# Respacing the cached-attention units of a decoder step on eight cores

**Profiler page.** How to read it: one execution, slowest core, us unless ns; L and a number is a source line. 1 busy time by engine, 2 the same in 40 slices (tenths; PEclk the granted TensorE clock), 3 DMA queues, 4 the chain that set the end, 5 groups by cost and what they waited for, 6 DMA issues and landing times.

```text
span 2058.9 us, 33059 instructions; the slowest of 8 cores (1990.5 to 2058.9 us)
## 1 busy us (share of the span) xinstructions
PE 1924.8 (93%) x12474; PEld 1119.9 (54%) x12474; DVE 799.2 (39%) x1349; ACT 366.5 (18%) x679; POOL 152.1 (7%) x176
## 2 busy tenths in 40 slices
PE   4789899987878999999999999999999999999997
PEld 2344454654544566666446565655656556565653
DVE  2546656644424622223243414234142341423126
ACT  2422121321222522222043000000000000000013
POOL 0000100110111010000000000000000000000000
PEclk9999999999989999999999999999999999999999
DMA  7853766996776386467867997877967556544404
GB/s 199 168 90 73 139 136 144 219 195 133 121 122 90 45 134 98 77 119 117 236 82 148 165 184 123 168 128 135 184 112 121 78 78 83 79 72 61 77 5 165
DMA packets 218970, 252.28 MB, mean 123 GB/s; under 512 B 8944, under 2 KB 190896, under 8 KB 214788
## 3 DMA queue, kind: packets, MB, share of 16 engines
q0 software_dynamic: 193216, 137.77, 49.3%
q1 hardware_dynamic: 22973, 66.01, 9.8%
q10 hardware_dynamic: 2616, 46.28, 7.8%
HBM read 365.16 MB, written 58.67 MB: 206 GB/s over the span
## 4 chain that ended last, share of the span: by engine, by line
PE 86%; DMA 5%; DVE 3%; issue 2%; ACT 2%; SPq 1%; ACTq 1%; DVEq 0%; POOL 0%; POOLq 0%
PE ps L202 86%; SPq L223 1%; DMA aW<-w_in 1%; DMA aU<-aubb 1%; DMA aq<-aqlow 1%; DMA ardb<-dnd 1%; DVE auP L202 1%; ACTq L223 0%; DMA atab<-tab 0%; DVE ahb L202 0%; ACT ahb L202 0%; DMA dnd<-aden 0%; DVE axacc L202 0%; ACT L202 0%; ACT ajunk L202 0%
## 5 line engine op out<-in xcount | busy, mean ns | idle before, releaser
L202 PE MATMUL ps<-amixT,aHW 128*128 128x352 bf16 x4224 | 632.0, 313 | 0.0
L202 PEld LDWEIGHTS ps<-amixT,aHW 128*128 128x128 bf16 x4224 | 412.9, 98 | 218.2 <-issue 0.2
L202 PE MATMUL ps<-ahT,aW 128*128 128x352 bf16 x2304 | 372.1, 321 | 1.8 <-DVE aubb L202 1.0
L202 PE MATMUL ps<-aHW,aaq 128*128 128x512 bf16 (+1 forms) x1584 | 318.2, 380 | 1.4 <-DVE aaq L202 0.4
L202 PEld LDWEIGHTS ps<-ahT,aW 128*128 128x128 bf16 x2304 | 228.2, 100 | 128.2 <-issue 3.8
L202 PE MATMUL ps<-aW,ahT 128*128 128x512 bf16 (+1 forms) x1296 | 283.4, 390 | 7.9 <-DMA aW<-w_in 4.8
L202 DVE TENSOR_TENSOR aaq<-ps,asgb 128x352 bf16<-128x352 f32 x132 | 69.3, 525 | 553.8 <-PE ps L202 553.8
L202 DVE TENSOR_TENSOR axacc<-ps,axacc 128x512 f32<-128x512 f32 x320 | 220.2, 691 | 66.1 <-PE ps L202 34.7
L202 PEld LDWEIGHTS ps<-aHW,aaq 128*128 128x128 bf16 (+1 forms) x1584 | 140.8, 98 | 176.4 <-issue 11.4
L202 PEld LDWEIGHTS ps<-aW,ahT 128*128 128x128 bf16 (+1 forms) x1296 | 133.9, 112 | 135.9 <-issue 25.5
L202 ACT ACTIVATE asgb<-ps 128x352 f32<-128x352 f32 x132 | 61.2, 464 | 819.8 <-PE ps L202 819.7
(11 more groups left out here) (156 smaller groups left out, 1088.9 us busy)
## 6 DMA issues: line engine op xcount, KB each, us to landing
aW<-w_in POOLq DMA_DIRECT2D x40, 1024.0 KB, 13.2
aHW<-w_gate POOLq DMA_DIRECT2D x22, 1024.0 KB, 11.0
aHW<-w_up POOLq DMA_DIRECT2D x22, 1024.0 KB, 17.4
aHW<-w_down POOLq DMA_DIRECT2D x22, 1024.0 KB, 13.6
aKr<-ck SPq DMA_DIRECT2D x36, 512.0 KB, 6.3
aVb<-cv POOLq DMA_DIRECT2D x36, 256.0 KB, 5.8
axb<-xown SPq DMA_DIRECT2D x8, 1024.0 KB, 8.7
axacc<-xown SPq DMA_DIRECT2D x8, 1024.0 KB, 14.4
```

Source lines behind the costliest of these rows:

```text
L202: self.q[eng].append(lambda e: getattr(e, meth)(*a, **kw).then_inc(s, 1))
```

**Starting point.**

| | us |
|---|---|
| the profiled execution, device time | 2060.45 |
| its span, core 0 (slowest) | 2058.9 |
| cores 2, 4, 6 | 2051.0, 2048.2, 2048.6 |
| cores 1, 3, 5, 7 | 1991.4, 1991.4, 1993.9, 1990.5 |
| TensorE busy, core 0 | 1924.8 (93%) |
| VectorE busy, core 0 | 799.2 (39%) |
| granted TensorE clock, core 0, mean | 0.976 |

**Reference program.**

```python
h = rms_norm(x, g_mix)
z = h @ w_in                       # glu | q | k | v | gate_conv | gate_attn
u = glu[..., :D_CONV] * jax.nn.sigmoid(glu[..., D_CONV:])
conv_out, new_conv = conv_branch(u, u_past, ...)       # 31 taps, layer norm, silu, w_pw
o_att, new_k, new_v = attend(q, k, v)  # 3 groups (window, dilation), 4 heads each, mixed
x = x + (gate_conv * conv_out + gate_attn * (o_att @ w_o_att)) @ w_out
x = x + (silu(hf @ w_gate) * (hf @ w_up)) @ w_down     # hf = rms_norm(x, g_ffn)
...
# attend for the sample rows, per group:
s = jnp.einsum('bthd,btjhd->bthj', q, kg) * ATT_SCALE  # 129 cached or new keys
p = jnp.exp(s - m)
o = jnp.einsum('bthj,btjhd->bthd', p, vg) / den[..., None]
```

**Change tried.** No K or V unit stands in the same slot as `snew` any more, and the first K unit of the first group comes one block later. What follows Exp on VectorE runs at the start of the next call of `kunits`. The accumulator in bank 7 is cleared in the first key pass. The four `prompt_norm` calls stand behind the units of one slot of the first `glu` phase, two of them in the middle of it and two at its end, and the two `U4` buffers change places on even cores.

```diff
-    U4 = [v3(ab(P + u4o + 2064 * i, 2064, 'U4'), 4) for i in range(2)]
+    U4 = [v3(ab(P + u4o + 2064 * (i if H else 1 - i), 2064, 'U4'), 4) for i in range(2)]
...
         def exps(g):
             S.op('act', lambda e: e.activation(out=PcA[:, g, :], in_=ScA[:, g, :], func=AF.Exp, scale=SCALE))
             S.op('act', lambda e: e.activation(out=PnA[:, g, :], in_=SnA[:, g, :], func=AF.Exp, scale=SCALE))
+            more.append(lambda: exps_rest(g))
+
+        def exps_rest(g):
             if g == 0:
                 p4 = v3(PcA[:, 0, :], 32)
...
+        more = []
+
         def kunits(n, banks):
+            while more:
+                more.pop()()
             for _ in range(n):
...
-                if vs['mm'] == 0:
-                    S.op('dve', lambda e: e.memset(zb, 0.0))
-                    S.op('pe', lambda e: e.matmul(PS[7][:, 0:128], lhsT=identb, rhs=zb, start=True, stop=False))
...
                 setup_rest()
+                S.op('dve', lambda e: e.memset(zb, 0.0))
...
-                if g == 0 and i < 5:
+                if g == 0 and i < 6:
+                    if i == 1:
+                        S.op('pe', lambda e: e.matmul(PS[7][:, 0:128], lhsT=identb, rhs=zb, start=True, stop=False))
                     if i == 3:
                         snew(0)
                     return
...
         def slot_q(g, n):
             def f(j):
+                if j == 6:
+                    snew(g)
+                    return
                 kunits(n[j % 2], (4, 5, 6))
                 vunits()
-                if j == 6:
-                    snew(g)
             return f
...
             if (ph, ti, n4) != (0, 1, 0):
                 kunits(1, (6,))
+            if (ph, ti, n4) == (0, 2, 0):
+                prompt_norm(2)
+                prompt_norm(3)
...
-        pn = [0]
-
         def slot(ph, ti, n4):
-            if (ph, ti, n4) in ((0, 1, 1), (0, 2, 0)):
-                for _ in range(3 if n4 else 1):
-                    prompt_norm(pn[0])
-                    pn[0] += 1
             kunits(1, (6,))
+            if (ph, ti, n4) == (0, 2, 0):
+                prompt_norm(0)
+                prompt_norm(1)
             vunits()
```

**Outcome.** Change in run time: -0.63%.

The time goes from 2057.71 to 2043.04 us (medians of five runs each); the ratio is 0.9937, 95% interval 0.9911 to 0.9963, so 0.6% faster. All comparisons here use undisturbed runs; in one profile of an experiment, core 4's clock was lower throughout, and that core is left out there.

What follows compares the result with a forecast made beforehand. On the even cores' first 700 us, TensorE was taken as the limit between short waits. Waits removed, faster matmuls and added cost, 3.9 + 2.9 + 2 + 5 + 5 - 2, gave 17 us off 2060: 2043 us, range 2030 to 2060.

Steps and rivals of the forecast that it cites:

- The two waits vanish, 3.9 and 2.9 us, and each gives 1.7 us of slow matmuls back: TensorE's waits for the cleared accumulator, 3.9 us, and the split new query rows, 2.9, vanish; 1.7 us of slow matmuls each.
- Behind the units, about 5 of the 6.4 us at the denominators are saved, and 1.7 more of slow matmuls: At the denominators, VectorE holds TensorE's unit; moving them behind the units saves about 5 of 6.4 us, plus 1.7.
- Of the wait of 5.2 us behind the last Exp, 2 are saved: TensorE's 5.2 us wait behind the last group's Exp shrinks by only 2, since a copy held ScalarE until 527.3.
- mostly hidden: Three units moving into the convolution stage cost VectorE 1.4 us each, but mostly without lengthening the time.
- The third group's first unit meets the scratch buffer in use, 2 us: In the third group, the first unit behind the new rows uses a scratch buffer still being copied, costing about 2 us.
- Three late units find their keys behind convolution copies, and the time becomes 2069: Strongest way to a slower end: three new 7.0 us waits with 1.7 of slow matmuls each, 26 us; no separate chance.

**Why the prediction was right in its time and wrong in its terms.**

The forecast was 2043 us within 2030 to 2060, and 2043.04 was measured. That they agree so closely is luck. The sum was 17 us off the 2060 of one execution; the medians differ by 14.7 us, from 2057.7. And about half of the 17 us did not come, while the attention passes gave more than was put down for them.

The main cause: on every even core the three attention passes, from the transposed sample rows to the first matmul of the convolution input, became shorter by 9 to 11 us, 332.6 to 322.6 in the mean of the four. That is 10 of the 11.2 us that these cores gained up to the end of the convolution stage. TensorE no longer waits there for the cleared accumulator (3.9 us on core 0) nor for the copy of the split query rows (2.9 us); of the 10 us, 5.6 are idle time, about 1.3, by an estimate, are K and V units that now run later, and the remaining 3 or so are left for the higher clock in the blocks behind the waits (on core 0, 16 matmuls in 3.62 us where they took 5.30). With the early clear and the later first unit alone the median span of the even cores was 2045.5 us, against 2051.6 before and 2038.7 after the whole change: about half of the gain (a third by the ratio of times, 0.9981 against 0.9937). The other half came when either the VectorE work behind Exp was put off to the next K units (2038.9 us) or the units were kept out of the slots of the new rows (2036.8 us).

- *The two waits vanish, 3.9 and 2.9 us, and each gives 1.7 us of slow matmuls back.* Right. The sum for the later first unit is 4.6, and its stretch, up to the first group's scores, became 4.1 us shorter; for the clear it is 5.6, and its stretch, up to the second group's scores, became 5.9 us shorter. But of this 5.9 the two parts alone brought only about 3, since on core 0 a wait behind the second group's new rows grew from 2.7 to 4.2 us beside them and another of 1.3 us (for num) moved into the stretch. The rest came with one of the other two parts.
- *Behind the units, about 5 of the 6.4 us at the denominators are saved, and 1.7 more of slow matmuls.* This step failed. VectorE's multiplication by the reciprocal denominators was moved behind the units. In company with the other parts that is worth nothing visible: with the denominators put back the even cores took 2038.1 us, with them moved 2038.7. The prediction read one wait off one engine and did not ask which transfer would be the next to be late. The denominators come by four broadcasts (one row copied to all 128 partitions) of 512 KB through the same queue as the keys, and with the denominators out of the way VectorE reached the next unit before its keys did: TensorE stood 11.9 us on core 0 where it had stood 6.4. With three of the four broadcasts left out that wait fell to 4.9, and the even cores to 2032.4 us. Moved alone, the denominators gained 5.4 us on the even cores. On core 0 TensorE then waited 9.6 us for the convolution's past rows, and its longest wait at a K unit behind them fell from 7.0 to 3.1.
- *Of the wait of 5.2 us behind the last Exp, 2 are saved.* That wait is gone, but the whole stretch from the third transpose of the convolution's past rows to the sums of the layer norm takes 143.7 us in the mean, before and after. The term was 2 us and measured none there. The three units that move into the convolution stage were put down as mostly hidden, and they are not: TensorE waits 3.1 us for one of them on each even core, in the place of the 5.2. From the third such transpose to the fourth it takes 13.1 us after, against 9.6 before; with the denominators moved alone it was 9.6 as well, with the early clear and the later first unit alone 13.1. That putting off the work behind Exp helps in the attention passes was not in the sum at all: added to those two parts, it shortened them from 326.9 to 323.5 us.
- *The third group's first unit meets the scratch buffer in use, 2 us.* The wait is there: on core 0 VectorE's half of that unit waits 4.5 us until the new query rows are copied out of the buffer (aq<-aqlow), and TensorE's wait behind it (for aqb, which ScalarE makes after it) went from 3.25 to 4.67 us, 1.4 more. The stretch that holds it became only 0.2 us longer, since on core 0 a wait of 1.6 us before it is gone; one of 1.3 us appeared in the stretch ahead.
- *Three late units find their keys behind convolution copies, and the time becomes 2069.* The rival was near the truth in kind: a key block was late, and TensorE waited 11.9 us on core 0, but behind the denominators' broadcasts and at an earlier unit. It took the place of an old wait instead of adding a whole one. Of the three late units one is waited for, 3.1 us, because VectorE is late, and not its keys.

So the sum of 17 us lost 8.7 of its terms, 5 and 1.7 at the denominators and 2 at Exp. What it had for the attention passes, 3.9, 2.9 and two times 1.7 less the 2 at the scratch buffer, makes 8.2, and 10 came, 1.3 of it work that only moved. How much the whole change gained is known no better than this: the profiled pair shows 11.2 us up to the end of the convolution stage, the median spans 12.9, the medians of the slowest core 14.7, and the interval of the ratio reaches from 7.6 to 18.3 us (0.0037 and 0.0089 of 2057.7).

**What to carry to other kernels.**

When a wait of an in-order engine ends on a transfer, list the transfers that the next instructions need and when each lands; if the next one is late by as much, moving the first wait only passes it on. What helped here was to issue fewer bytes ahead of the late transfer (2032.4 us against 2038.7). A wait for work that could be done much earlier, such as a clear that merely stands behind other work, is the safer one to take out, and even here other waits grew beside it. Work that moves out of one stage has to be looked up where it arrives: the unit that was to be hidden cost 3.1 us. Parts of a change need not add: test each beside the others, and not only alone.

**What was not expected of the hardware.**

A 512 KB block of keys, with a median landing time of 6.3 us over the kernel before, took 21.6 us on core 0 behind the four broadcasts and 12.7 behind one. The stretch up to the first scores took 47.8, 46.1, 44.5 or 42.9 us on different cores and kernels, in steps of 1.6 to 1.7 us. That is the difference between 5.30 and 3.62 us for one block of 16 matmuls of 512 columns: such a block loses the higher clock for part of its length (5.30 is less than twice 3.62) or not at all. The length of the wait just ahead does not decide which: on core 0 the same wait of 1.83 us for a K unit, some 300 us into the span, was followed by 5.30 us before and by 3.61 after. What decides it is not shown. Behind the long wait for the keys in the changed kernel the granted clock of core 0 was 0.50 from 450 to 460 us, in the views of stretches and in the timeline so:

```profile
450.00:460.00 10.00, 3.74 (x14) 1.91 (x15) 3.65 (x4) 0.73 (x3) 0.00 (x0) 0.50 0.81 215
```

```profile
457.05 4.36 PE L202 MATMUL ps<-ahT,aW 128*128 128x352 bf16 x16
...
461.67 2.55 PE L202 MATMUL ps<-ahT,aW 128*128 128x352 bf16 x16
```

The first block after the wait took 4.36 us, the next 2.55. The Trainium skill, "TensorE: Matmul & The Clock Gate", Part 1, names the two levels, 1.2 and 2.4 GHz; the granted clocks of 0.50 and 1.00 agree.
